# One more pair of the down projection with seven products: pair 11 of the second sweep

**Trace summary.** One profiled execution on the slowest core, in us unless ns is written; L12 is line 12 of the kernel. 1 busy time (PEld: TensorE's weight loads), 2 busy tenths in 40 slices (PEclk: granted clock), 3 DMA queues, 4 the chain that ended last, 5 costly groups with the idle time before them and its releaser, 6 DMA issues.

```text
span 1084.1 us, 16509 instructions
## 1 busy us (share of the span) xinstructions
PE 1072.6 (99%) x5759; PEld 917.0 (85%) x5759; DVE 863.7 (80%) x1157; ACT 611.9 (56%) x822; POOL 85.1 (8%) x86
## 2 busy tenths in 40 slices
PE   9999999999999999999999999999999999999996
PEld 7888888888888888888888888888888888888885
DVE  6765888887768577968779688796889999989997
ACT  6445555555555454544545445454454777868783
POOL 2000111111100000101101011010110100000000
PEclk9999999999999999999999999999999999999998
DMA  9766787776589688797887978979877699979992
GB/s 341 270 193 207 247 251 244 234 244 206 166 325 355 179 262 291 231 357 233 292 312 229 335 254 278 320 234 322 265 257 253 220 345 362 342 246 315 377 351 79
DMA packets 167578, 293.38 MB, mean 271 GB/s; under 512 B 9475, under 2 KB 77921, under 8 KB 163440
## 3 DMA queue, kind: packets, MB, share of 16 engines
q1 hardware_dynamic: 166672, 290.69, 79.5%
q0 software_dynamic: 544, 1.69, 0.4%
q10 hardware_dynamic: 320, 0.47, 0.1%
HBM read 259.19 MB, written 33.55 MB: 270 GB/s over the span
## 4 chain that ended last, share of the span: by engine, by line
PE 98%; DVE 1%; ACT 0%; issue 0%; DVEq 0%; ACTq 0%
PE acc L743 16%; PE acc L651 12%; PE acc L653 12%; PE acc L652 12%; PE acc L751 8%; PE bank_s L743 8%; PE bank_tr L743 8%; PE bank_tr L751 4%; PE bank_s L751 4%; PE bank_s L653 2%; PE bank_s L652 2%; PE bank_s L651 2%; PE bank_tr L653 1%; PE bank_tr L652 1%; PE bank_tr L651 1%; PE bank_s L799 0%
## 5 line engine op out<-in xcount | busy, mean ns | idle before, releaser
L1014 ACT ACTIVATE w_hi<-raw 128x1024 fp32r<-128x1024 f32 x292 | 309.6, 1061 | 403.7 <-PE acc L653 135.6
L1313 DVE TENSOR_TENSOR w_lo<-raw,w_hi 128x1024 fp32r<-128x1024 f32 x292 | 357.0, 1227 | 167.8 <-ACT w_hi L1014 166.9
L743 PE MATMUL acc<-h_both,w_hi 128*128 128x512 f32 x768 | 238.5, 392 | 0.0
L743 PEld LDWEIGHTS acc<-h_both,w_hi 128*128 128x128 f32 x768 | 137.9, 189 | 23.2 <-DVE rstd_row L1695 0.2
L751 PE MATMUL acc<-h_both,w_lo 128*128 128x256 f32 x768 | 154.2, 282 | 0.0
L751 PEld LDWEIGHTS acc<-h_both,w_lo 128*128 128x128 f32 x768 | 125.9, 191 | 7.5
L743 PE MATMUL bank_s<-h_both,w_hi 128*128 128x512 f32 x384 | 118.6, 390 | 0.0
L743 PE MATMUL bank_tr<-h_both,w_hi 128*128 128x512 f32 x384 | 118.6, 390 | 0.0
L651 PE MATMUL acc<-w_hi,h_both 128*128 128x512 f32 (+1 forms) x288 | 111.9, 389 | 1.0 <-DVE h_both L1327 1.0
L653 PE MATMUL acc<-w_hi,h_both 128*128 128x512 f32 (+1 forms) x288 | 109.0, 378 | 0.0
L652 PE MATMUL acc<-w_lo,h_both 128*128 128x512 f32 (+1 forms) x288 | 108.8, 378 | 0.0
(11 more groups left out here) (324 smaller groups left out, 1766.9 us busy)
## 6 DMA issues: line engine op xcount, KB each, us to landing
raw<-in_w_ffn_in SPq DMA_DIRECT2D x176, 512.0 KB, 4.3
raw<-in_w_in SPq DMA_DIRECT2D x130, 256.0 KB, 3.3
stage<-in_w_ffn_out SPq DMA_DIRECT2D x24, 1024.0 KB, 8.3
kept_sums<-stage SPq DMA_DIRECT2D x24, 1024.0 KB, 6.4
raw<-in_w_ffn_out SPq DMA_DIRECT2D x47, 512.0 KB, 6.4
raw<-kept_sums SPq DMA_DIRECT2D x23, 768.0 KB, 7.0
raw<-in_w_out SPq DMA_DIRECT2D x32, 512.0 KB, 4.9
raw<-in_w_in SPq DMA_DIRECT2D x19, 512.0 KB, 10.4
```

What stands on the lines that cost most here:

```text
L743: ins = mm(banks[ft // 2][:, ft % 2, :], w_hi[:, slot, q * COLS + ft * P:q * COLS + (ft + 1) * P], h_both[:, 2 * k + q, :, :].rearrange("p ...
L1014: run(w_hi[:, n % SPLIT, :], raw[:, n % RAW, :], ACT.Copy).then_inc(hi_ready, 1)
L1313: tt(w_lo[:, n % SPLIT, :], raw[:, n % RAW, :], w_hi[:, n % SPLIT, :].bitcast(F32), ALU.subtract).then_inc(lo_ready, 1)
```

**Old kernel.**

| | before |
|---|---|
| median of 3 runs | 1086.13 us (1086.0 to 1086.72) |
| the profiled execution's own time | 1086.03 us |
| its span in the trace | 1084.1 us |
| TensorE (PE) busy | 1072.6 us, 99% |
| VectorE (DVE) busy | 863.7 us, 80% |
| ScalarE (ACT) busy | 611.9 us, 56% |
| chain of waits, share on PE | 98% |
| DMA | 293.38 MB, mean 271 GB/s |

**Computes.**

```python
h = rms_norm(x, ln1[l]);  p = h @ w_in[l]                  # 2048 x 5376
x = x + concat([retention(p), swa_sink_attention(p)]) @ w_out[l]
h = rms_norm(x, ln2[l]);  u = h @ w_ffn_in[l]              # 2048 x 11264
a, b = jnp.split(u, 2, axis=-1)
a = causal_depthwise_conv(a, conv_w[l], conv_b[l])
x = x + (jax.nn.gelu(a, approximate=False) * b) @ w_ffn_out[l]   # 5632 x 2048
y = rms_norm(x, ln_f)
```

**Modification.** Pair 11 of the second sweep (pair 33 of 44) changes from eight products to seven. Its weight blocks are staged in the attention phase, as a seventh use of the staging buffer `head_stage`, in head step 6; `kept_sums` grows by one entry. Its three token sums are formed by four VectorE instructions of 128x128 after the splits of pair 29, in `u_sum`, and not in `g_sums`. Pairs 28 to 38 now all have seven products; before, 33 stood between them with eight.

```diff
@@ -86,7 +86,10 @@
 S_PAIRS = sorted(sum(S_SETS, []))
 S_SLOT = {pair: i for i, pair in enumerate(sum(S_SETS, []))}
 S_SUMS = 4 * len(S_SETS)
-HEAD_STAGED = [(sweep, p) for sweep in range(2) for p in THIRD_SET]
+LATE = (1, 11)
+LATE_PAIR = LATE[0] * DOWN_PAIRS + LATE[1]
+LATE_SUMS_AT = LATE_PAIR - 4
+HEAD_STAGED = [(sweep, p) for sweep in range(2) for p in THIRD_SET] + [LATE]
 HEAD_BUFFER = 4
 STAGE_USES = (11, 11, 1, 1, len(HEAD_STAGED))
 OUT_STAGED = [(0, 4), (1, 4), (0, 7), (1, 7)]
@@ -117,7 +120,7 @@
 
 
 def is_seven(pair):
-    return pair % DOWN_PAIRS in S_SLOT
+    return pair % DOWN_PAIRS in S_SLOT or pair == LATE_PAIR
 
 
 def sevens_before(pair):
@@ -125,6 +128,8 @@
 
 
 def kept_index(sweep, p):
+    if (sweep, p) == LATE:
+        return 2 * len(S_PAIRS)
     own = [p in pairs for pairs in S_SETS].index(True)
     return 2 * sum(map(len, S_SETS[:own])) + len(S_SETS[own]) * sweep + S_SETS[own].index(p)
 
@@ -333,6 +338,11 @@
         def part_lo_block(r, block):
             return part_lo(r)[:, block, :] if block < 4 else part_lo_sums(r)[:, block - 4, :]
 
+        def g_sum(r):
+            if r == LATE_PAIR:
+                return u_sum[:, 0:3 * P].rearrange("p (a n) -> p a n", a=3)
+            return g_sums[:, S_SLOT[r % DOWN_PAIRS]]
+
         def g_pair(r):
             kt = 2 * (r % DOWN_PAIRS)
             return g_tok[:, kt:kt + 2, :].rearrange("p k (t n) -> p (k t) n", t=TOK)
@@ -447,6 +457,7 @@
         g_hi_ready = sem("g_hi_ready")
         g_lo_ready = sem("g_lo_ready")
         g_sums_ready = sem("g_sums_ready")
+        late_sums_ready = sem("late_sums_ready")
         stage_landed = [sem(f"stage_landed{j}") for j in range(len(STAGE_USES))]
         stage_summed = [sem(f"stage_summed{j}") for j in range(len(STAGE_USES))]
         stage_stored = [sem(f"stage_stored{j}") for j in range(len(STAGE_USES))]
@@ -1201,9 +1212,11 @@
                         act.wait_ge(stage_stored[j], 16 * uses)
                 if is_seven(r):
                     act.wait_ge(g_sums_ready, S_SUMS)
+                if r == LATE_PAIR:
+                    act.wait_ge(late_sums_ready, 4)
                 ins = run(part_hi(r)[:, 0:4, :], g_pair(r), ACT.Copy)
                 if is_seven(r):
-                    ins = run(part_hi(r)[:, 4:7, :], g_sums[:, S_SLOT[r % DOWN_PAIRS]], ACT.Copy)
+                    ins = run(part_hi(r)[:, 4:7, :], g_sum(r), ACT.Copy)
                 ins.then_inc(g_hi_ready, 1)
 
             def hi_pair(r):
@@ -1575,8 +1588,12 @@
                         if k in (5, 6):
                             stage_sums(HEAD_BUFFER, i, 2, j, k - 5)
                     attention_step(i * 2 + j, j, i + 4 * j, split)
-            for s in range(len(HEAD_STAGED), RET_HEADS):
-                attention_step(s, s % 2, s // 2 + 4 * (s % 2), lambda k: lo(ahead + 8 * s + k))
+            for s in range(len(HEAD_STAGED) // 2 * 2, RET_HEADS):
+                def split(k):
+                    lo(ahead + 8 * s + k)
+                    if k in (5, 6) and s < len(HEAD_STAGED):
+                        stage_sums(HEAD_BUFFER, 0, 1, s, k - 5)
+                attention_step(s, s % 2, s // 2 + 4 * (s % 2), split)
 
             def add_block(b, last_tile, banks, added):
 
@@ -1638,7 +1655,7 @@
                 dve.wait_ge(g_hi_ready, r + 1)
                 ins = tt(part_lo(r)[:, 0:4, :], g_pair(r), part_hi(r)[:, 0:4, :].bitcast(F32), ALU.subtract)
                 if is_seven(r):
-                    ins = tt(part_lo_sums(r), g_sums[:, S_SLOT[r % DOWN_PAIRS]],
+                    ins = tt(part_lo_sums(r), g_sum(r),
                              part_hi(r)[:, 4:7, :].bitcast(F32), ALU.subtract)
                 ins.then_inc(g_lo_ready, 1)
 
@@ -1661,6 +1678,18 @@
                 out, in0, in1, op = ((s3, g11, g21, ALU.subtract), (g21, g21, g22, ALU.add),
                                      (s2, g21, g11, ALU.subtract), (s4, g12, s2, ALU.subtract))[step]
                 tt(out, in0, in1, op).then_inc(g_sums_ready, 1)
+
+            def late_token_sums():
+
+                g11, g21, g12, g22 = (g_pair(LATE_PAIR)[:, i, :] for i in range(4))
+                s2, s3, s4 = (g_sum(LATE_PAIR)[:, i, :] for i in range(3))
+                tt(s3, g11, g21, ALU.subtract).then_inc(late_sums_ready, 1)
+                dve.wait_ge(late_sums_ready, 1)
+                tt(g21, g21, g22, ALU.add).then_inc(late_sums_ready, 1)
+                dve.wait_ge(late_sums_ready, 2)
+                tt(s2, g21, g11, ALU.subtract).then_inc(late_sums_ready, 1)
+                dve.wait_ge(late_sums_ready, 3)
+                tt(s4, g12, s2, ALU.subtract).then_inc(late_sums_ready, 1)
 
             def up_group(group, n, turn, last=False):
 
@@ -1764,6 +1793,8 @@
             for r in range(2, LAST_PAIR + 1):
                 g_rest(r)
                 lo_pair(r)
+                if r == LATE_SUMS_AT:
+                    late_token_sums()
                 if r in X_OUT_AT:
                     others_out(r // DOWN_PAIRS)
                 if r == DOWN_PAIRS + 1:
@@ -1893,7 +1924,7 @@
     args = [nc.dram_tensor(name, a.shape, mybir.dt.from_np(a.dtype), kind="ExternalInput").ap()
             for name, a in arrays.items()]
     out = nc.dram_tensor("out_y", (1, SEQ, D_MODEL), F32, kind="ExternalOutput").ap()
-    kept_sums = nc.dram_tensor("kept_sums", (2 * len(S_PAIRS), P, 4 * COLS), F32, kind="Internal").ap()
+    kept_sums = nc.dram_tensor("kept_sums", (2 * len(S_PAIRS) + 1, P, 4 * COLS), F32, kind="Internal").ap()
     build(nc, *args, out, kept_sums)
     result = run_bass_kernel_spmd(nc, [arrays], core_ids=[0])
     return result.results[0]["out_y"]
```

**Outcome.** The edit hardly moved the run time (+0.16%).

The changed kernel took 1088.09 us (median of 22 runs) against 1086.36 us for the kernel before on the same chips: a ratio of 1.0016, 95% interval 1.0010 to 1.0022. It is 1.7 us slower, where 0.68 us less was forecast. 1088.09 us lies above the stated range (1084.9 to 1087.3 us). One run of each kernel took over 5 ms; it counts in the medians, not in the ratio.

The account below looks back on a forecast made before the run. TensorE, busy 60.00 of 60 us in the second sweep, was taken to bound the kernel; additions beside it were to cost nothing. 1086.13 - 0.68 = 1085.45 us, said as 1085.5, range 1084.9 to 1087.3 us.

Parts of the forecast that it names:

- The product saved: Pair 33, second sweep: one product of three matmuls at 0.226 us goes, taking 0.68 us off TensorE's path to the end.
- Nothing else on that path changes: On TensorE's path, which sets the end, only the 0.68 us goes; everything added lies beside it.
- VectorE's added work: Pair 33's weight and token sum splits, at most 2.30 us, plus four small sums, about 1 us, beside TensorE's path.
- The buffered pairs should absorb that.: Second sweep, DMA share already 1.00: buffered pairs hide the added 0.79 MB, 2.2 us at 364 GB/s.
- a lead of 3.6 us over TensorE: Pair 32's sums are split 3.6 us before first use; pair 33's extra work eats most, not all, of the lead behind.
- The staging in the attention phase: 1 MB in, 1 MB out and four sums repeat what six head steps do already; should be free.
- strongest rival: Long seven-product run drains rings; 2.2 us transfer, 2.3 us splits become TensorE waits: 1089.9 us; slower by over 0.2%: 0.10.

**Why the prediction was wrong.**

**The product saved.** The forecast was that TensorE sets the end and that three matmuls of 0.226 us, 0.68 us, come off it. The matmuls did go. But in the kernel before TensorE led the end by a hair only: VectorE waited just 0.52 us for it in front of the last additions. With one product left out of the kernel before, and nothing else, the median fell by 0.4 us (1086.44 to 1086.02 us, an interval too wide to part it from 0.68 us). In its trace VectorE's wait was gone, and ScalarE waited 3.7 us for weights in the second sweep, where it had waited 0.2 us: a TensorE that is 0.68 us sooner asks for weights that have not landed. "Nothing else on that path changes" was wrong here. That the chain of waits is 98% TensorE says that TensorE was always the last to be ready, not by how much.

**VectorE's added work.** 2.3 us for the splits and 1 us for the four sums were estimated; 2.1 and 1.18 us were measured. The sizes were right.

**The step that failed: "The buffered pairs should absorb that."** The prediction held that the pairs in the rings absorb the added transfer. It counted bytes (0.79 MB, 2.2 us at 364 GB/s) against the rings, and VectorE's added work against a lead of 3.6 us over TensorE. The lead that mattered was another: the time between the issue of a load and the moment at which ScalarE wants it. It gave out most clearly at pair 37, four pairs behind the changed pair 33, whose loads are issued right behind that of the gain row. In the kernel before they were issued from 1021.74 us on and used at 1032.12 us, 10.4 us later. In the changed kernel they were issued from 1024.53 us on, and the last landed 10.2 us later, at 1034.7 us. Behind full queues the loads took all of the 10.4 us, and there was no margin left, neither for a later issue nor, as the run with one product less shows, for a TensorE that is sooner.

**The main cause.** The change makes the loads of pair 37 start 2.8 us later (0.3 us of it that execution was behind from its start), straight behind the 1 MB of the gain row, in a stretch where the DMA queues are full (share 1.00, 372 GB/s from 990 to 1050 us, 374 GB/s before). They start later because each waits for a raw slot that VectorE frees, and VectorE has 3.3 us more to do. ScalarE then waits 2.76 us for them, and 0.5 to 1.1 us for each of the next five pairs. VectorE stands still 0.9 us less than before (1.7 against 2.6 us) and comes to the tail 2.2 us later; TensorE, waiting for its splits, gets through 170 matmuls from 1030 to 1070 us instead of 181. That the collision with the gain row is needed was tested: with the gain row cut from 1 MB to 256 KB the changed kernel took 1086.19 us instead of 1088.09 us, while the same cut left the kernel before at 1086.35 us (1086.44 us without it). The loss of 1.7 us needs the gain row's transfer, and appears only with the change. The way from there to the end over pair 37 is read from the traces, and less firmly: with the short gain row ScalarE still waited 7.4 us for loads in the second sweep (8.1 us with the full one), so its waits added up do not measure the loss. Whether any other 0.79 MB left out of this stretch would do the same was not tested.

**Why neither half of the added cost is the cause alone.** With most of the added read left out (128 KB instead of 768 KB) it took 1087.64 us, without VectorE's added work 1087.35 us, and without both 1087.48 us, against 1086.28 us for the kernel before. All three stay 0.10 to 0.11% above it. By the medians 0.4 to 0.7 us came back, but the intervals hold the full loss too. The bytes left out were asked for 15 us before the gain row, and full raw slots kept the queues from using the time (share 0.91 there). And with VectorE's work gone, pair 37's load was issued only 0.9 to 1.3 us sooner (1.1 to 1.6 us, with the executions set to the same time in the first sweep), since pair 33 now takes one of two buffers for split weight sums: pair 34's split waited until 1019.68 us where it had started at 1017.55 us. That last link is read from the traces; no run with a third buffer was made.

**The staging in the attention phase** was held to be free. It was, to 0.3 us: from 250 to 300 us TensorE did 270 matmuls in both kernels, with the DMA rate up from 186 to 229 GB/s, and the same split of the first sweep starts at 904.63 us before and at 904.92 us after.

**What was right, and what stays open.** The prediction's strongest rival, a long run of pairs with seven products that drains the rings, was the right mechanism; its 1089.9 us, with 2.2 us of transfer and 2.3 us of splits in full, were too high, since only part of both came out. How much of the 1.7 us is TensorE's waiting and how much VectorE's unbroken work at the end was not settled. Moving the gain's four multiplications (2.49 us) from VectorE to GpSimd made both kernels slower (1089.73 and 1087.72 us); in both traces three of VectorE's splits beside them took 1.1 us longer each. Nor was it tried whether the changed kernel with a later gain row, at full length, beats the kernel before.

**What to carry to other kernels.**

Where the DMA share is at 1.00, ask of each tile when it is issued, when it lands and when it is first wanted; a mean rate or a count of buffered pairs does not tell the margin. A pair that is cheap for the helping engines is what refills the rings: to make it like its neighbours can cost more than its own work, above all where a one-off transfer falls into the same stretch. Before counting on a product saved, ask also what a TensorE that is sooner will find: weights that land just in time are late as soon as they are wanted earlier. Cut a suspected transfer in the kernel before as well as in the changed one; only the difference between the two belongs to the change.

**What the runs showed of the hardware.**

VectorE and GpSimd slowed each other down by far more than was expected. While GpSimd made its four multiplications of 128x512 from SBUF in the kernel before, three subtractions of VectorE with two SBUF inputs took 1.1 us longer each, whatever their length (0.68 to 1.79, 0.55 to 1.65, 2.28 to 3.38 us). The one in front of them, at 1031.53 us, took its usual 1.76 us, though GpSimd's row runs from 1029.47 to 1037.74 us. GpSimd's own operation went from 1.27 us alone to 8.27 / 4 = 2.07 us. In the changed kernel it was three subtractions again (1.75 to 2.84, 0.68 to 1.78, 0.55 to 1.63 us), and the four multiplications took 12.64 us. The Trainium skill, page "SBUF — State Buffer", section "Who interferes with whom", says that a VectorE instruction with two SBUF inputs contends with a GpSimd instruction that reads SBUF. The trace agrees, by those 1.1 us, in three instructions of each kernel; of four more that began within GpSimd's row in the changed kernel, three kept their length and one took 0.1 us longer.

The DMA queues of this one core moved 372 to 374 GB/s over 60 us at a share of 1.00 to 1.01, and up to 415 GB/s in single stretches of 10 us. Of the 22 MB in those 60 us, 1 MB was the gain row. The Trainium skill, page "DMA: Bandwidth & Descriptors", section "Specifications", gives about 358 GB/s as a core's share of the memory and 435 GB/s as the ceiling of the fabric; the sustained rate lay above the first and well below the second.
